# Two transformer blocks on one core: rotation additions on GpSimd, rectifying on ScalarE, and the key norm and top rounds reordered

## The edit

The additions that end a rotation move from VectorE to GpSimd. The index scores are rectified by ScalarE into SBUF, and VectorE weights and sums them, mask included, in four fused instructions where it had four weighted rectifications, a reduction and an addition. The rectified stick logits come from ScalarE too. The norm of the two sliding-window keys goes ahead of the stick sums, their rotation goes one unit earlier and swaps places with that of the first two queries. Four top rounds, not two, run beside the projection's units, and three behind the last row maximum become one.

```diff
--- before.py
+++ after.py
@@ -47,9 +47,9 @@
 KEY_I, VALUES, STICK, QUERY_C, QUERY_A = 2, 4, 8, 14, 18
 KEYS = (3, 12, 13)
 GAIN_OF = {3: 2, 12: 7, 13: 7, **{QUERY_C + i: 3 for i in range(4)}, QUERY_A: 0, QUERY_A + 1: 0}
-ROPES = ((0, 2), (2, 1), (3, 1), (10, 2), (8, 2), (12, 2), (14, 2))
-KEY_ROPES = {2: 1, 4: 2}
-ROTATED_AFTER = {2: 0, 5: 1, 12: 2, 16: 3, 17: 4, 18: 5, 19: 6}
+ROPES = ((0, 2), (2, 1), (3, 1), (8, 2), (10, 2), (12, 2), (14, 2))
+KEY_ROPES = {2: 1, 3: 2}
+ROTATED_AFTER = {2: 0, 5: 1, 12: 2, 15: 3, 16: 4, 18: 5, 19: 6}
 HEADS = {"c0": (10, 8, 1, 4, 0), "c1": (12, 9, 2, 6, 64), "a": (14, 3, 0, 0, 128), "b": (4, 6, 3, 2, 256)}
 SCORED = [(g, n) for g in ("b", "c0", "c1", "a") for n in range(2)]
 SOFT = SCORED[2:]
@@ -1756,6 +1756,14 @@
             cos = const("cos", T)[:, None, :].broadcast_to([P, chunks, T])
             pool.tensor_tensor(RO[:, r % 2, 0:chunks, :], F[:, at:at + chunks, :], cos, ALU.mult).then_inc(cosd, 1)
 
+        def rotated(l, r):
+
+            at, chunks = ROPES[r]
+            pool.wait_ge(rot_read, 7 * l + r + 1)
+            pool.wait_ge(cosd, 7 * l + r + 1)
+            pool.tensor_tensor(F[:, at:at + chunks, :], RO[:, r % 2, 0:chunks, :], SN[:, r % 2, 0:chunks, :],
+                               ALU.add).then_inc(rope_done, 1)
+
         cut = slice(KC // 2, KC)
 
         def low(u, i=0):
@@ -1791,9 +1799,11 @@
             lows(first, base + 4)
             for x in range(IN_UNITS):
                 low(base + x + 4)
-                for r, after in enumerate((1, 4, 11, 15, 16, 17, 19)):
+                for r, after in enumerate((1, 4, 11, 14, 16, 17, 19)):
                     if x == after:
                         cosine(l, r)
+                if x in ROTATED_AFTER:
+                    rotated(l, ROTATED_AFTER[x])
             if l == DEPTH - 1:
                 pool.wait_ge(o_read, 8 * DEPTH)
                 pool.dma_start(C[:, COMMON_W:COMMON_W + SECOND_W], consts2).then_inc(consts2_in, 16)
@@ -2250,7 +2260,18 @@
                 chain.wait()
                 chain(act.activation(dst, dst, ACT.Exp, scale=-1.0))
                 chain.wait()
-                act.activation(dst, dst, ACT.Ln, bias=EPSC[:, 1:2]).then_inc(bl, 1)
+                act.activation(dst, dst, ACT.Ln, bias=EPSC[:, 1:2])
+
+            def stick_positive(n):
+
+                act.wait_ge(bq, 2 * l + n)
+                act.activation(STK[:, :, 0:P * (n + 1)], SM[:, n, :, 0:P * (n + 1)], ACT.Relu).then_inc(bl, 1)
+
+            def index_positive(n):
+
+                act.wait_ge(index_done, 2 * l + n + 1)
+                w = P * (n + 1)
+                act.activation(SM[:, n, :, 0:w], INDEX[:, :, 0:w], ACT.Relu).then_inc(index_read, 1)
 
             def stick_exps(n):
 
@@ -2274,16 +2295,21 @@
                 else:
                     act.activation(F[:, f, :], PS[:, bank, 0:T], ACT.Copy).then_inc(bank_read[bank], 1)
                 next_high(base, 0, x)
+                if x == 7:
+                    index_positive(0)
                 if x == 9:
                     key_roots(0)
+                    index_positive(1)
+                if x == 13:
+                    stick_logs(0)
+                    stick_positive(0)
                 if x == 14:
-                    stick_logs(0)
+                    key_roots(1)
                 if x == 15:
-                    key_roots(1)
-                if x == 16:
                     stick_logs(1)
                 if x == 17:
                     stick_exps(0)
+                    stick_positive(1)
             act.wait_ge(stats_done, l + 1)
             inverse_root(QRS[:, :, :, :], QV[:, :, :, :],
                          PS[:, 6, 0:24].rearrange("p (a b c) -> p a b c", a=2, b=3), 1.0 / 64, (qs_read, l + 1), qs_done)
@@ -2578,11 +2604,9 @@
                 turned_by = sin[:, None, :].broadcast_to([P, chunks, T])
                 rotated = PS[:, 4, 0:chunks * T].rearrange("p (a b) -> p a b", a=chunks)
                 dve.wait_ge(rot_done, 7 * l + r + 1)
+                if r >= 2:
+                    dve.wait_ge(rope_done, 7 * l + r - 1)
                 dve.tensor_tensor(SN[:, r % 2, 0:chunks, :], rotated, turned_by, ALU.mult).then_inc(rot_read, 1)
-                dve.wait_ge(rot_read, 7 * l + r + 1)
-                dve.wait_ge(cosd, 7 * l + r + 1)
-                dve.tensor_tensor(F[:, first:first + chunks, :], RO[:, r % 2, 0:chunks, :], SN[:, r % 2, 0:chunks, :],
-                                  ALU.add).then_inc(rope_done, 1)
 
             def key_norm(c):
 
@@ -2597,23 +2621,16 @@
                     evicted(dve, base + VALUES + n)
                     chain(dve.tensor_scalar(COL[:, 4 * n:4 * n + 4], V[:, n, 192:196], 1.0 / 16, None, ALU.mult))
 
-            def index_terms(n):
-
-                w = P * (n + 1)
-                dve.wait_ge(index_done, 2 * l + n + 1)
-                chain.wait()
-                for p, h in enumerate(PLACE):
-                    ins = dve.tensor_scalar(SM[:, n, p, 0:w], INDEX[:, p, 0:w], 0.0,
-                                            COL[:, 4 * n + h:4 * n + h + 1], ALU.max, ALU.mult)
-                ins.then_inc(index_read, 1)
-
             def index_sum(n):
 
                 w = P * (n + 1)
                 dve.wait_ge(index_read, 2 * l + n + 1)
-                chain(dve.tensor_reduce(WK[:, n, 0:w], SM[:, n, :, 0:w].rearrange("p h t -> p t h"), AX.X, ALU.add))
-                chain.wait()
-                chain(dve.tensor_tensor(WK[:, n, 0:w], WK[:, n, 0:w], causal[:, n, 0:w], ALU.add))
+                before = causal[:, n, 0:w]
+                for p, h in enumerate(PLACE):
+                    chain.wait()
+                    chain(dve.scalar_tensor_tensor(WK[:, n, 0:w], SM[:, n, p, 0:w], COL[:, 4 * n + h:4 * n + h + 1],
+                                                   before, ALU.mult, ALU.add))
+                    before = WK[:, n, 0:w]
 
             def highest():
 
@@ -2652,11 +2669,7 @@
             def stick_sums(n):
 
                 w, logs = P * (n + 1), PRX[n]
-                dve.wait_ge(stick_read, 2 * l + n + 1)
-                dve.wait_ge(bq, 2 * l + n)
-                chain(dve.tensor_scalar(STK[:, :, 0:w], SM[:, n, :, 0:w], 0.0, None, ALU.max))
                 dve.wait_ge(bl, 2 * l + n + 1)
-                chain.wait()
                 for h in range(4):
                     chain(dve.tensor_tensor_scan(STK[:, h, 0:w][:, ::-1], logs[:, h, 0:w][:, ::-1],
                                                  STK[:, h, 0:w][:, ::-1], 0.0, ALU.add, ALU.add))
@@ -2670,30 +2683,28 @@
                 if x == 5:
                     rope(1)
                     index_weights()
-                if x == 7:
-                    index_terms(0)
                 if x == 8:
                     index_sum(0)
-                if x == 9:
-                    index_terms(1)
                 if x == 10:
                     key_norm(0)
-                if x == 11:
                     index_sum(1)
                 if x == 12:
                     rope(2)
                 if x == 13:
                     stick_begin(0)
-                if x in (12, 13):
+                if x in (11, 12, 13):
                     highest()
+                if x == 13:
+                    highest()
+                if x == 14:
+                    stick_begin(1)
+                    key_norm(1)
                 if x == 15:
-                    stick_begin(1)
+                    rope(3)
                     stick_sums(0)
                 if x == 16:
-                    key_norm(1)
-                    rope(3)
+                    rope(4)
                 if x == 17:
-                    rope(4)
                     stick_sums(1)
                 if x in (18, 19):
                     rope(x - 13)
@@ -2752,8 +2763,6 @@
             end("c0", 1)
             highest()
             begin("c1", 1)
-            highest()
-            highest()
             highest()
             select()
             heads_sum(0)
```

## The program it belongs to

```python
def _mixing(h, w_in, qn_a, kn_a, qn_c, kn_c, sinks, g_out, w_o, cos, sin):
    qa, ka, va, qi, ki, wi, qb, kb, vb, qc, kc, vc = jnp.split(h @ w_in, _split_points(), axis=-1)
    qa, ka = _rope(_rms(qa, qn_a), cos, sin), _rope(_rms(ka, kn_a), cos, sin)
    qi, ki = _rope(qi, cos, sin), _rope(ki, cos, sin)
    oa = _dsa(qa, ka, va, qi, ki, wi)
    ob = _stick_breaking(qb, kb, vb)
    qc, kc = _rope(_rms(qc, qn_c), cos, sin), _rope(_rms(kc, kn_c), cos, sin)
    oc = _swa_sinks(qc, kc, vc, sinks)
    return _rms(jnp.concatenate([oa, ob, oc], axis=2), g_out) @ w_o
# _rope: [x1 * cos - x2 * sin, x2 * cos + x1 * sin]
# _dsa, for each block of 128 queries, 64 keys selected out of 256:
    rel = relu(einsum('bqhd,bsd->bqhs', qi, ki))
    score = einsum('bqh,bqhs->bqs', wi, rel) * idx_scale        # then the causal mask
    _, sel = lax.top_k(score, n_sel)                            # softmax over the selected keys
# _stick_breaking:
    z = q @ k * scale
    log_keep = where(strict, log_sigmoid(-z), 0)
    a = exp(log_sigmoid(z) + reversed_cumsum(log_keep) - log_keep)
```

## Where the time went without the edit

| | |
|---|---|
| median of 3 runs | 2332.48 us (2330.95 to 2336.49) |
| the profiled execution | 2333.0 us, its span 2331.2 us |
| mean granted TensorE clock | 0.982 |
| TensorE busy | 2231.2 us (96%) |
| VectorE busy | 1309.9 us (56%) |
| ScalarE busy | 1112.3 us (48%) |
| GpSimd busy | 768.7 us (33%) |

### Profiler output for the unedited kernel

How to read it: one execution, slowest core, us unless ns; L and a number is a source line. 1 busy time by engine, 2 the same in 40 slices (tenths; PEclk the granted TensorE clock), 3 DMA queues, 4 the chain that set the end, 5 groups by cost and what they waited for, 6 DMA issues and landing times.

```text
span 2331.2 us, 41120 instructions
## 1 busy us (share of the span) xinstructions
PE 2231.2 (96%) x14780; PEld 1942.7 (83%) x14780; DVE 1309.9 (56%) x2274; ACT 1112.3 (48%) x2324; POOL 768.7 (33%) x563
## 2 busy tenths in 40 slices
PE   7889998989999899999999999999989999999998
PEld 4759998857899797878878669888879999787998
DVE  3758999676336735551243665364465564437663
ACT  3555553555455525442364663232334565647553
POOL 2404885422565321122322002212223235221443
PEclk9999999989999999999999999999999999999999
DMA  8665998656766332223222112223223335222554
GB/s 304 206 219 178 326 313 321 207 169 227 261 185 194 113 91 64 64 67 96 82 75 84 33 37 91 92 71 96 93 69 122 100 108 173 83 88 66 168 162 140
DMA packets 159781, 328.47 MB, mean 141 GB/s; under 512 B 17696, under 2 KB 21024, under 8 KB 159520
## 3 DMA queue, kind: packets, MB, share of 16 engines
q1 hardware_dynamic: 159504, 325.80, 43.6%
q0 software_dynamic: 144, 0.85, 0.1%
HBM read 325.53 MB, written 1.05 MB: 140 GB/s over the span
## 4 chain that ended last, share of the span: by engine, by line
PE 65%; issue 14%; DVE 10%; POOL 5%; ACT 2%; DMA 2%; SPq 1%; POOLq 0%; ACTq 0%; DVEq 0%
PE PS L1847 13%; PE PS L1848 13%; PE PS L1849 13%; PE PS L1892 4%; PE PS L1894 4%; PE PS L1893 4%; POOL WL L1764 4%; DVE WORK L2527 3%; DVE WL L2425 2%; PE PS L730 2%; PE PS L710 1%; DMA RAW<-stream 1%; POOL AR L1784 1%; DMA WORK<-mods 1%; PE PS L744 1%
## 5 line engine op out<-in xcount | busy, mean ns | idle before, releaser
L1764 POOL TENSOR_TENSOR WL<-RAW,WH 128x512 fp32r<-128x512 f32 x434 | 621.6, 1434 | 1456.8 <-ACT WH L2159 1305.4
L1847 PE MATMUL PS<-AR,WH 128*128 128x256 f32 (+1 forms) x2632 | 859.3, 326 | 3.3 <-DVE AR L1615 1.9
L1848 PE MATMUL PS<-AR,WH 128*128 128x256 f32 (+1 forms) x2632 | 845.2, 321 | 0.0
L1849 PE MATMUL PS<-AR,WL 128*128 128x256 f32 (+1 forms) x2632 | 845.1, 321 | 0.0
L2159 ACT ACTIVATE WH<-RAW 128x512 fp32r<-128x512 f32 x840 | 490.7, 626 | 307.4 <-PE PS L1849 184.1
L2425 DVE TENSOR_TENSOR WL<-RAW,WH 128x512 fp32r<-128x512 f32 x434 | 379.7, 875 | 447.7 <-ACT WH L2159 446.3
L1847 PEld LDWEIGHTS PS<-AR,WH 128*128 128x128 f32 x2632 | 498.2, 189 | 59.3 <-issue 13.4
L1848 PEld LDWEIGHTS PS<-AR,WH 128*128 128x128 f32 x2632 | 498.2, 189 | 41.6 <-issue 2.9
L1849 PEld LDWEIGHTS PS<-AR,WL 128*128 128x128 f32 x2632 | 497.8, 189 | 39.8
L1892 PE MATMUL PS<-WH,AR 128*128 128x256 f32 x768 | 219.2, 285 | 0.0
L1894 PE MATMUL PS<-WH,AR 128*128 128x256 f32 x768 | 216.3, 282 | 0.0
(11 more groups left out here) (310 smaller groups left out, 3116.3 us busy)
## 6 DMA issues: line engine op xcount, KB each, us to landing
RAW<-stream SPq DMA_DIRECT2D x868, 256.0 KB, 3.0
WORK<-mods SPq DMA_DIRECT2D x144, 512.0 KB, 5.9
WORK<-stream SPq DMA_DIRECT2D x68, 256.0 KB, 4.8
C<-consts SPq DMA_DIRECT2D x1, 1088.0 KB, 7.4
XX<-xT SPq DMA_DIRECT2D x1, 1024.0 KB, 9.7
XX<-ctxT SPq DMA_DIRECT2D x1, 1024.0 KB, 7.5
outT<-XX SPq DMA_DIRECT2D x1, 1024.0 KB, 4.8
C<-consts POOLq DMA_DIRECT2D x1, 832.0 KB, 6.9
```

Source lines behind the costliest of these rows:

```text
L1764: pool.tensor_tensor(WL[:, u % 4, cut, :], raw(u, 1), WH[:, u % 4, cut, :].bitcast(f32), ALU.subtract).then_inc(lo_done[1], 1)
L1847: pe.matmul(out, WH[:, u % 4, k, :], moving[:, 0, k, :], start=(k == 0), stop=False)
L1848: pe.matmul(out, WH[:, u % 4, k, :], moving[:, 1, k, :], start=False, stop=False)
L1849: last = pe.matmul(out, WL[:, u % 4, k, :], moving[:, 0, k, :], start=False, stop=(k == KC - 1))
```

## Measured

The edit hardly moved the run time (-0.4%).

The changed kernel takes 2324.27 us, the median of 10 runs (2317.32 to 2331.54), against 2332.45 us (10 runs, 2330.82 to 2337.56). The ratio is 0.996, with a 95% interval of 0.9949 to 0.9971: faster by 0.3 to 0.5%. The forecast was 2313 us with a range up to 2324. The profiled execution took 2322.74 us, so its trace shows a gain of about 10 us where the medians differ by 8.

The account below looks back on a forecast made before the run. TensorE, busy 96% of the span, was taken to bound the kernel. Per layer 2.2 + 2.9 + 4.7 = 9.8 us, less about 0.3, gave 19 us for both layers: 2313 us, range 2304 to 2324.

Parts of the forecast that it names:

- the first wait: TensorE's 5.1 us wait for the rotation of the two sliding-window keys; 2.2 us go and 2.9 stay, per layer.
- The second wait: TensorE's 4.7 us wait for the mask from the top rounds; 2.9 us go and 1.8 stay, per layer.
- The chain: Key sums end at 96.9 us, then 0.6 us until ScalarE is free, 2.1 of roots, 2.9 of VectorE passes: about 102.5.
- The clock: TensorE's half clock after both waits, 2.3 and 4.7 us lost a layer; two thirds of 7.0 us, 4.7, counted as won.
- Waits of 2 to 3 us probably keep the clock high: After TensorE's two shortened attention waits; the reason for counting two thirds of the 7.0 us a layer as won.
- less about 0.3 us for ScalarE's and GpSimd's added work: Deduction in the attention stage for work moved to these engines; about 0.3 us off the 9.8 us of a layer.
- their new work mostly hides: ScalarE and GpSimd have idle time in the attention stages, so their added work was said to cost little.

Follow-up runs that it names:

- second profile: The whole change, unaltered against the changed kernel, executed and profiled again; 2321.14 us (6 runs), ratio 0.9951.

## Afterwards

### Why the kernel became faster by 8 us and not by 19

The forecast was 2313 us from a sum of 9.8 us less 0.3 for each of two layers; the kernel took 2324.3.

The main cause of the gain is the wait for the mask of the selected keys. Two of the three top rounds that stood between the last row maximum and the mask moved to places where VectorE was mostly idle, and TensorE's wait fell from 4.7 to 1.8 us in each layer. With that move alone the kernel before took 2323.6 us, a ratio of 0.9961, and the whole change 0.9960. With everything but that move it took 2331.3 us, a ratio of 0.9994 (0.9982 to 1.0007). By these ratios the parts are worth 9.1 and 1.4 us and the whole 9.3, which adds up within the intervals. With the last of the three rounds ahead as well, which left a wait of 0.4 us, it took 2315.9, a ratio of 0.993.

What is missing from 19 us is, in the attention stages (from the first index scores of a layer to the first output transposes), that the first wait shrank by only half of what was forecast (about 2 us for both layers) and that new waits came up where the forecast had 0.3 us a layer (3 to 4 us more). Another 2 to 5 us lie outside these stages or between profile and median.

Point by point:

- The second wait, for the mask, 4.7 to 1.8 us. The prediction took it from two rounds of 1.44 us: 2.9 us won. Right to the tenth in both layers.
- The first wait, for the rotated keys, 5.1 to 2.9 us, 2.2 us won. It was 3.5 and 4.0 us in the first profile and 4.0 and 3.9 in the second, 1.0 to 1.6 us won. The mechanism is right, that the norm no longer waits for the stick sums and that TensorE asks a unit earlier (at 99.55 us, forecast 99.6). The chain was about 0.5 us longer in the first layer: keys at 102.98 us, not 102.5.
- The clock, 4.7 of the 7.0 us that half clock was said to cost a layer. The profile of the whole change shows 4.1 us won back behind the mask and 0.9 and 0.5 behind the keys, 5.0 and 4.6 us. The sum was right, the reason only in part. Waits of 3.4 to 4.0 us still lost the clock in all eight stages of four profiles, and one of 3.2 us, in the kernel without the moved rounds, kept it in layer one (3.8 us to the next rotation) and lost it in layer two (6.7 us). A wait of 1.8 us kept it at 1.00 in both layers of the whole change, in both its profiles, and lost it in both layers of the kernel with the rounds alone (0.50 for some 6 us, 2.5 to 2.7 us lost), and in both of the kernel with the keys rotated later. "Waits of 2 to 3 us probably keep the clock high" was too sure; that the clock term came out right is partly luck.
- The step that failed: "less about 0.3 us for ScalarE's and GpSimd's added work", with "their new work mostly hides". At the last rotation (0.5 us) and at the first two turns (1.2 and 0.7 us, less 0.55 that was there) TensorE waited 1.9 us more in each layer of both profiles. With the waits ahead of the last rotation, the new waits less those that went were 1.2 and 3.6 us in the two layers of the first profile, and 2.2 and 1.6 in the second. The largest is 2.0 us in the second layer of the first profile (the row below, of its waits over the whole span), for VectorE to read the first stick logits. VectorE came to them behind a top round that is new at unit 11 and a fused sum that took 3.0 us, so the moved rounds weren't free either. In the second profile this wait was 0.9 us, in the first layer, and with the rounds moved alone 1.0 us there, where the kernel before had 0.4.

```profile
PE PS L2035 <- DVE WORK L2666: 2.0, 1, 2.0
```

- Behind that is a step that was left out. The sum counted every microsecond taken from the first wait as won, with nothing given back behind it. With the keys rotated a unit later the first wait fell from 3.5 to 0.8 us and the clock stayed high behind it. Then TensorE waited 1.6 us for VectorE at the rotation before the last, in both layers, because VectorE's scans and products stand in order ahead of it. In layer one the clock fell behind that wait, 3.0 us were lost, and the last rotation started at 123.2 us, where it had started at 123.0 in the whole change. In layer two it kept the clock, waited 1.3 us at the last rotation, and began that one 1.5 and 3.7 us sooner than in the two profiles of the whole change. With everything but the rounds the first wait was 1.9 us shorter in both layers, and the last rotation came 4.1 us sooner in layer one, where the clock stayed high, and not at all in layer two, where it fell.

Where the new waits at the last rotation and the first turn come from can be read in the profile of the whole change, on VectorE, GpSimd and ScalarE in turn:

```profile
115.50 4.90 DVE L2674 TENSOR_TENSOR_SCAN WORK<-XX,WORK 128x256 f32<-128x256 f32 x4 [0.61 <-ACT WORK L2268]
...
122.18 0.68 DVE L2609 TENSOR_TENSOR WORK<-PS,C 128x512 f32<-128x512 f32 x1
...
124.75 1.11 DVE L2466 TENSOR_TENSOR WORK<-WORK 128x24 f32<-128x24 f32 x1
125.89 1.19 DVE L2468 SCALAR_TENSOR_TENSOR WORK<-WORK 128x24 f32<-128x24 f32 x1
127.11 0.18 DVE L2472 SCALAR_TENSOR_TENSOR WORK<-WORK 128x24 f32<-128x24 f32 x1
```

```profile
115.98 1.66 POOL L1757 TENSOR_TENSOR WORK<-WORK,C 128x512 f32<-128x512 f32 x1
117.60 1.67 POOL L1772 TENSOR_TENSOR WL<-RAW,WH 128x512 fp32r<-128x512 f32 x1
122.94 1.65 POOL L1764 TENSOR_TENSOR WORK<-WORK 128x512 f32<-128x512 f32 x1 [3.67 <-DVE WORK L2609]
124.56 1.26 POOL L1772 TENSOR_TENSOR WL<-RAW,WH 128x512 fp32r<-128x512 f32 x1
125.78 1.25 POOL L1757 TENSOR_TENSOR WORK<-WORK,C 128x512 f32<-128x512 f32 x1
127.18 1.27 POOL L1764 TENSOR_TENSOR WORK<-WORK 128x512 f32<-128x512 f32 x1
```

```profile
128.54 0.60 ACT L2343 ACTIVATE WORK<-PS 128x512 f32<-128x512 f32 x1 [4.27 <-POOL WORK L1764]
```

The second scans now fall on GpSimd's cosine product and low half, and take 4.9 us where the same four took 2.4 before, when GpSimd was idle beside them. The rotation's product behind them is late, GpSimd's additions queue up (122.94 to 128.45), and the first turned copy on ScalarE waits 4.3 us for the last of them; TensorE's 1.2 us wait is for that copy. Yet GpSimd seems the better place for the additions: with them back on VectorE the kernel took 2327.2 us, a ratio of 0.9976 against the whole change's 0.9960. TensorE then waited 2.0 us for VectorE at the first turn of each layer, no more than the new waits that went, but the clock fell to 0.50 behind it and cost about 1.5 us a layer. That the doubled scans are the cause of the late product was not tried by itself.

The last part of the gap lies outside these stages and between profile and median. Summed over both layers, the stage was 13.1 us shorter in the first profile and 14.2 in the second, against 19 predicted. The medians of the whole kernel fell by 8.2 and 11.9 us. Outside this stage the first profile was 2.5 us longer than before and the second 2.5 us shorter, and the runs of the changed kernel spread from 2315 to 2332 us, with the mean granted clock from 0.990 to 0.983. So a part of this kernel's time hangs on what the clock does in each execution. Where the longest of these runs lose it stays open, since both profiles were of shorter ones (2322.7 and 2316.6 us).

### What to carry to other kernels

The last long wait of a stage, behind which nothing else is waited for, is worth its full length and what half clock costs behind it: 2.9 and 4.1 us a layer here, but only 2.9 and some 1.5 where the shortened wait still lost the clock. A wait in the middle of a stage is worth its length less the waits that come up behind it on the other engines' chains, and less the clock that these can cost. Ask for each wait that a change shortens what the same engine waits for next, and whether that comes sooner too. Compare the time between two landmarks, not only the list of waits: it is the fixed work, the waits and what half clock adds. Put work that only feeds the last instruction of a chain into the idle time ahead of the chain's last input: here each round of 1.4 us moved across `begin("c1", 1)` came off TensorE's wait for the mask whole. See who waits for what the moved work now delays: here it was the read of the stick logits.

### What the runs showed of the hardware

A TensorE wait of 1.8 us, for the same mask in kernels that do the same work around it, was followed by a granted clock of 1.00 in six stages of three profiles (the whole change twice, and with the additions back on VectorE) and by 0.50 (1.2 GHz) from 1.0 to 2.3 us after the restart in four stages of two others (the rounds moved alone, and the keys rotated later). In one profile, with the keys rotated later, a wait of 1.6 us at the same rotation was followed by 0.50 in the first layer and by 1.00 in the second. What tells them apart isn't settled. The Trainium skill, page "TensorE: Matmul & The Clock Gate", section "What's actually happening", says that what watches TensorE's activity runs freely and doesn't start anew with the kernel, so that the moment at which the clock changes varies. The 1.0 to 2.3 us from restart to fall behind one and the same wait agree with it; why one kernel kept the clock in all its stages and another lost it in all of them no run here shows.

VectorE's instructions with two operands in SBUF stretch by whole GpSimd instructions: instructions of 24 elements a partition took 1.11 and 1.19 us beside GpSimd's of 1.25 us, and 0.18 us when one began between two of them, and four scans went from 2.4 to 4.9 us (5.6 with the keys rotated later). The Trainium skill, page "SBUF — State Buffer", sections "Who interferes with whom" and "Summary: rules for kernel authors", says that a VectorE instruction with two inputs in SBUF and a GpSimd instruction that reads SBUF contend, and that the later one waits for the whole of the other; these rows agree with it.
